# Cache rows copied in paced pieces, and the group norm folded into the scan, in a hybrid decoder kernel

## What was changed

Four edits:

1. POOL's three copies of the cache rows are gone. SP issues them as 32 pieces (`slid_rows`), one ahead of each of 32 consecutive split units from `split_at[5]` on, which is the second unit of FFN 0. For each sample: 120 rows, 504 rows, and twice 508 rows. At the end POOL also waits for `slid_done`.
2. The group norm's last step is done per chunk. Ahead of the scan DVE turns `BON` into (BON + bias) * G and `G` into weight * G, over all columns. `finish(n)` then multiplies R of one chunk with G and adds BON into `cat`. `finish(n-1)` stands at the end of DVE's work on chunk n, `finish(NCH-1)` after the loop, where `cat_ready` is signalled.
3. `spread_queries` for layer 0 moves ahead of the scan, to the same place. SP loads memory rows of pair 0 as soon as the new states are stored (POOL's stores now count in `states_stored`), those of pair 1 at `cat_ready`, ahead of the residual stream. The buffers of the queries and of pair 0 and 1 are placed elsewhere for that.
4. ACT loads the table set that holds both logarithm and exponential once, ahead of the scan.

```diff
+    CACHE_ROWS = [(g, b, r0, r1) for b in range(NB) for g, r0, r1 in ((0, 0, 120), (1, 0, 504), (2, 0, 508), (2, 508, 1016))]
@@ SP, layer0_inputs
+                sp.wait_ge(st_out, CM)
+                sp.wait_ge(states_stored, 16 * CM)
+                memory_rows(0, 0)
                 sp.wait_ge(st_t, CM + 1)
                 sp.wait_ge(cat_ready, 1)
+                memory_rows(0, 1)
                 sp.wait_ge(h_saved, 16)
                 sp.wait_ge(state_stored, 16)
                 sp.dma_start(flat(h), h_scratch).then_inc(h_back, 16)
-                for g in range(PAIRS):
-                    if g >= 2:
-                        sp.wait_ge(sm_t, MEM_VALUES[g - 2])
+                for g in range(2, PAIRS):
+                    sp.wait_ge(sm_t, MEM_VALUES[g - 2])
                     memory_rows(0, g)
@@ SP, the loop over units
+            def slid_rows(g, b, r0, r1):
+                sp.dma_start(O[10 + g][b, r0:r1].rearrange("l k h d -> l (k h d)"),
+                             I[f"cache_win_g{g}"][b, r0 + TS:r1 + TS].rearrange("l k h d -> l (k h d)")).then_inc(slid_done, 16)
+
             for n, (src, nk, w, _, parts) in enumerate(units):
                 if n in between:
                     between[n]()
+                if split_at[5] <= n < split_at[5] + len(CACHE_ROWS):
+                    slid_rows(*CACHE_ROWS[n - split_at[5]])
                 if n >= RING:
@@ POOL
-            pool.wait_ge(factors_ready, 1)
-
-            for name, o in (("cache_win_g0", 10), ("cache_win_g1", 11), ("cache_win_g2", 12)):
-                L = I[name].shape[1]
-                store(O[o][:, 0:L - TS].rearrange("b l k h d -> b (l k h d)"),
-                      I[name][:, TS:L].rearrange("b l k h d -> b (l k h d)"))
             pool.wait_ge(st_out, CM)
@@ ACT
             prepare(0)
+            nc.scalar.preload_act_table_set("natural_log_exp_and_others")
@@ DVE, ahead of the scan
+            spread_queries(att[0]["qs"][0], qmem[:, :, :]).then_inc(qs_ready, 1)
+            for c in range(CM):
+                v.scalar_tensor_tensor(BON[:, c, :], BON[:, c, :], vec[:, c, LNX_B:LNX_B + 1], G[:, c, :], ALU.add, ALU.mult)
+            for c in range(CM):
+                ins = v.tensor_scalar(G[:, c, :], G[:, c, :], vec[:, c, LNX_W:LNX_W + 1], None, ALU.mult)
+            link(ins)
             dve.wait_ge(s0_t, CM)
@@ DVE, the scan
+            def finish(n):
+
+                j = cols(order[n])
+                dve.wait_ge(turned_out, 4 * (n + 1) + (6 if n < NCH - 2 else 3 if n == NCH - 2 else 0))
+                link(v.tensor_tensor(R[:, :, j], R[:, :, j], G[:, :, j], ALU.mult))
+                return v.tensor_tensor(cat0[:, 0:CM, j], R[:, :, j], BON[:, :, j], ALU.add)
@@
                     centre(n)
+                    finish(n - 1)
             scale_outputs(NCH - 1)
-            dve.wait_ge(turned_out, 4 * NCH)
-            cat0 = att[0]["cat"]
-            for c in range(CM):
-                ins = v.tensor_scalar(R[:, c, :], R[:, c, :], vec[:, c, LNX_W:LNX_W + 1], vec[:, c, LNX_B:LNX_B + 1], ALU.mult, ALU.add)
-            link(ins)
-            link(v.tensor_tensor(flat(R), flat(R), flat(BON), ALU.add))
-            v.tensor_tensor(flat(cat0[:, 0:CM, :]), flat(R), flat(G), ALU.mult).then_inc(cat_ready, 1)
+            finish(NCH - 1).then_inc(cat_ready, 1)
```

More of the change, by code:

```diff
@@ L78 @@
 A_SQY, A_SQH = 0, BIG
-ATT = ({"cat": A_CAT, "p": 21888, "pt": 23936, "qs": 9600, "kt": 10112, "v": 12160},
-       {"cat": 18432, "p": 20736, "pt": 36352, "qs": 3456, "kt": 24832, "v": 29440, "k": 34048})
+ATT = ({"cat": A_CAT, "p": 21888, "pt": 23936, "qs": 39168, "kt": 10112, "v": (27648, 28672, 12160, 13184)},
+       {"cat": 18432, "p": 20736, "pt": 36352, "qs": 3456, "kt": 24832, "v": (29440, 30464, 31488, 32512), "k": 34048})
 A_K1 = (23808, 39424, 14208)
@@ L318, in trunk @@
             a["kt"] = [at(o["kt"] + i * 512, 2, MEMT) for i in range(4)]
-            a["kv"] = [at(o["v"] + i * 1024, 2, 512) for i in range(4)]
+            a["kv"] = [at(o["v"][i], 2, 512) for i in range(4)]
         kc, qc, vc = at(A_KC, CM, T), at(A_QC, CM, T), at(A_VC, CM, T)
@@ L341, in trunk @@
         k_dil = [rows_of(ATT[1]["k"]), [at(A_K1[0], 4, 256), at(A_K1[1], 4, 256), at(A_K1[2], 256)], rows_of(A_QC)]
-        v_dil = [rows_of(o) for o in (ATT[1]["v"], ATT[1]["v"] + 2304, A_VCLASS, A_QC + 2304)]
+        v_dil = [rows_of(o) for o in (ATT[1]["v"][0], ATT[1]["v"][0] + 2304, A_VCLASS, A_QC + 2304)]
         assert A_QC + 2 * 2304 + 256 <= A_MASKN and A_VCLASS + 2304 <= A_VS and A_K1[2] >= A_MASKN + PAIRS * 3 * NS
@@ L416, in trunk @@
         w_hi, w_lo, x_hi, x_lo = [sem(n) for n in ("w_hi", "w_lo", "x_hi", "x_lo")]
-        y_scaled, state_stored = sem("y_scaled"), sem("state_stored")
+        y_scaled, state_stored, states_stored = sem("y_scaled"), sem("state_stored"), sem("states_stored")
         kv_saved, kv_back, phase_a_stored = sem("kv_saved"), sem("kv_back"), sem("phase_a_stored")
-        out_done = sem("out_done")
+        out_done, slid_done = sem("out_done"), sem("slid_done")
         mkt_t, mkt_ready = sem("mkt_t"), sem("mkt_ready")
@@ L601, in _ @@
             pool.dma_start(O[9][0], shift_out[1:9, :]).then_inc(phase_a_stored, 16)
-            pool.wait_ge(factors_ready, 1)
-            for name, o in (("cache_win_g0", 10), ("cache_win_g1", 11), ("cache_win_g2", 12)):
-                L = I[name].shape[1]
-                store(O[o][:, 0:L - TS].rearrange("b l k h d -> b (l k h d)"),
-                      I[name][:, TS:L].rearrange("b l k h d -> b (l k h d)"))
             pool.wait_ge(st_out, CM)
             for c in range(CM):
-                store(O[8][0].rearrange("b (c h) v k -> (h v) b c k", h=2)[:, :, c, :], s0_raw[:, :, c, :])
+                pool.dma_start(O[8][0].rearrange("b (c h) v k -> (h v) b c k", h=2)[:, :, c, :],
+                               s0_raw[:, :, c, :]).then_inc(states_stored, 16)
             pool.wait_ge(st_out, CM + 1)
@@ L634, in _ @@
             pool.wait_ge(out_done, 16 * stores[0])
+            pool.wait_ge(slid_done, 16 * len(CACHE_ROWS))
         @block.tensor
@@ L1833, in _, with spread_queries @@
                         v.tensor_tensor(xt_all[j], bank6(4 * i + 2), xt_all[j], ALU.add).then_inc(inv_x, 1)
+            def spread_queries(dst, src):
+                link(v.memset(dst, 0.0))
+                for c in range(2):
+                    for i in range(2):
+                        hd = 2 * c + i
+                        ins = v.tensor_copy(dst[hp(i), :, c, hd * TS:(hd + 1) * TS],
+                                            src[hp(i), c, TP:T].rearrange("p (b t) -> p b t", b=NB))
+                return ins
+            spread_queries(att[0]["qs"][0], qmem[:, :, :]).then_inc(qs_ready, 1)
[4 more added lines that the diff above has]
+            link(ins)
             dve.wait_ge(s0_t, CM)
@@ L1866, in scale_outputs @@
                 v.tensor_tensor(on_buf[n % 2], o_centred, each(small[:, 30:36], HD), ALU.mult).then_inc(on_ready, 1)
+            cat0 = att[0]["cat"]
+            def finish(n):
[3 more added lines that the diff above has]
+                return v.tensor_tensor(cat0[:, 0:CM, j], R[:, :, j], BON[:, :, j], ALU.add)
             mask_batches(KK)
```

9 lines of the change are left out of this document (removed).

## What the kernel has to compute

```python
def rwkv7_layer(xn, shift0, S0, v_first, li, W):
    ...
    S, o = wkv7_scan(S0.astype(f32), rh, wh, kh, vh, kk, ah)
    mean = jnp.mean(o, axis=-1, keepdims=True)
    var = jnp.mean(jnp.square(o - mean), axis=-1, keepdims=True)
    o = ((o - mean) * lax.rsqrt(var + LNX_EPS)).reshape(B, T, MIX_WIDTH)
    o = o * W['a_lnx_w'][li].astype(f32) + W['a_lnx_b'][li].astype(f32)
    bonus = jnp.sum(rh * kh * W['a_r_k'][li].astype(f32), axis=-1, keepdims=True) * vh
    o = (o + bonus.reshape(B, T, MIX_WIDTH)) * g.astype(f32)
    return o.astype(xn.dtype), q_mem, S, v

def sample_sources(k_sh, v_sh, win_bufs):
    ...
    for g, buf in enumerate(win_bufs):
        L = buf.shape[1]
        ks = jnp.concatenate([buf[:, :, 0].astype(k_sh.dtype), k_sh[:, :, g]], axis=1)
        vs = jnp.concatenate([buf[:, :, 1].astype(v_sh.dtype), v_sh[:, :, g]], axis=1)
        srcs.append((ks, vs, L))
        bufs.append(jnp.stack([ks, vs], axis=2)[:, -L:])
    return srcs, bufs
```

## The kernel as it stood

| | us |
|---|---|
| three runs | 2134.75, 2135.13, 2150.99 |
| median | 2135.13 |
| profiled execution, its own time | 2153.79 |
| span in its trace | 2152.0 |
| PE busy | 1883.4 (88%) |
| DVE busy | 794.0 (37%) |
| ACT busy | 626.3 (29%) |
| mean granted TensorE clock | 0.926 of full |

### One profiled run, no edit

How to read it: one execution, slowest core, us unless ns; L and a number is a source line. 1 busy time by engine, 2 the same in 40 slices (tenths; PEclk the granted TensorE clock), 3 DMA queues, 4 the chain that set the end, 5 groups by cost and what they waited for, 6 DMA issues and landing times.

```text
span 2152.0 us, 39560 instructions
## 1 busy us (share of the span) xinstructions
PE 1883.4 (88%) x18300; PEld 1724.7 (80%) x18300; DVE 794.0 (37%) x1094; ACT 626.3 (29%) x1009; POOL 24.4 (1%) x40
## 2 busy tenths in 40 slices
PE   8999708988894799999999989957888899999996
PEld 6667507987793689999999979935646899999995
DVE  2546103432354425441443244354312544234422
ACT  4333002430252534112221142134543421222122
POOL 0000000000000000000000000010000000000000
PEclk9999859986797899999999999977998999999998
DMA  7211863000102221223331322034183132233111
GB/s 264 87 58 65 275 239 93 4 3 2 31 4 88 79 64 54 79 68 100 84 88 55 109 95 97 31 136 121 51 215 113 55 83 74 74 103 93 55 55 44
DMA packets 208676, 187.66 MB, mean 87 GB/s; under 512 B 13928, under 2 KB 199400, under 8 KB 207328
## 3 DMA queue, kind: packets, MB, share of 16 engines
q1 hardware_dynamic: 204416, 144.00, 22.8%
q0 software_dynamic: 4096, 41.13, 5.4%
HBM read 170.85 MB, written 41.13 MB: 99 GB/s over the span
## 4 chain that ended last, share of the span: by engine, by line
PE 58%; ACT 3%; DVE 3%; DMA 1%; issue 0%; POOL 0%; DVEq 0%; SPq 0%
PE banks L703 46%; PE banks L1220 3%; PE banks L676 2%; PE banks L990 2%; ACT arena L1471 1%; PE banks L1178 1%; PE banks L1087 1%; PE banks L1147 1%; PE banks L1105 1%; DMA out<-arena 0%; PE banks L1052 0%; POOL out L619 0%; DVE arena_r L2010 0%; DVE arena L2034 0%; ACT arena_r L1605 0%
## 5 line engine op out<-in xcount | busy, mean ns | idle before, releaser
L703 PE MATMUL banks<-arena_r 128*128 128x288 f32 x7440 | 1004.9, 297 | 12.9 <-DVE arena_r L2023 12.9
L703 PEld LDWEIGHTS banks<-arena_r 128*128 128x128 f32 x7440 | 998.5, 189 | 15.8 <-issue 13.1
L2010 DVE TENSOR_TENSOR arena_r<-ring,arena_r 128x2048 fp32r<-128x2048 f32 (+2 forms) x84 | 166.8, 1988 | 279.4 <-ACT arena_r L1605 279.4
L662 PE MATMUL banks<-arena,ring 128*128 128x288 f32 (+2 forms) x808 | 199.8, 409 | 72.4 <-issue 71.5
L662 PEld LDWEIGHTS banks<-arena,ring 128*128 128x128 f32 (+2 forms) x808 | 150.4, 187 | 120.3 <-issue 73.0
L1605 ACT ACTIVATE arena_r<-ring 128x2048 fp32r<-128x2048 f32 (+2 forms) x84 | 140.1, 1670 | 199.6 <-PE banks L703 199.5
L990 PE MATMUL banks<-consts,arena 128*128 128x128 f32 (+3 forms) x548 | 86.8, 306 | 80.9 <-DMA arena<-in_cache_mem 39.7
L990 PEld LDWEIGHTS banks<-consts,arena 128*128 128x128 f32 (+3 forms) x548 | 65.8, 159 | 105.0 <-issue 51.1
L1296 ACT ACTIVATE arena<-banks 128x576 f32<-128x576 f32 (+1 forms) x77 | 49.8, 648 | 301.9 <-PE banks L662 183.7
L835 PE MATMUL banks<-consts,arena 64*64 64x64 f32 x2256 | 105.7, 241 | 17.5 <-DVE arena L1866 8.5
L830 PE MATMUL banks<-arena 64*64 64x64 f32 x3312 | 114.3, 220 | 7.0 <-DVE arena L1825 3.1
(11 more groups left out here) (214 smaller groups left out, 1420.9 us busy)
## 6 DMA issues: line engine op xcount, KB each, us to landing
ring<-in_w_ffn_in SPq DMA_DIRECT2D x88, 512.0 KB, 5.0
ring<-in_w_ffn_out SPq DMA_DIRECT2D x32, 704.0 KB, 4.6
out<-in_cache_win_g POOLq DMA_DIRECT2D x1, 16256.0 KB, 103.6
ring<-in_a_w_in SPq DMA_DIRECT2D x10, 1024.0 KB, 5.0
arena<-in_cache_win_g SPq DMA_DIRECT2D x80, 128.0 KB, 6.1
arena<-in_cache_mem SPq DMA_DIRECT2D x16, 512.0 KB, 4.6
arena<-in_cache_win_g SPq DMA_DIRECT2D x16, 512.0 KB, 6.0
out<-in_cache_win_g POOLq DMA_DIRECT2D x1, 8064.0 KB, 56.7
```

Of the source, the lines that this page charges most:

```text
L662: last = mm(banks[0:m, s + a, 0:HALF], w[0:parts, k, c0:c0 + m], x[0:parts, k, a * HALF:(a + 1) * HALF], start=(k == 0), stop=(k == nk - 1))
L703: last = mm(banks[:, s + a, 0:HALF], w[i][:, k, c0:c0 + P], x[j][:, k, a * HALF:(a + 1) * HALF], start=(k == 0 and m == 0), stop=(k == nk ...
L2010: last = v.tensor_tensor(lo, ring[:, n % RING, 0:nk * w], hi.bitcast(F32), ALU.subtract)
```

## Timing with the edit

The kernel now needs 4.5% less time.

The changed kernel takes **2050.49 us** in the median of four runs (2044.04 to 2053.74). The kernel before, run beside it, takes 2143.06 (four runs, 2134.75 to 2154.74). The medians differ by 92.6 us. The ratio, which is not the quotient of the two medians (0.9568), is **0.9548**, with a 95% interval of 0.9503 to 0.9593, which is 97 us less, by the interval 87 to 107. The forecast was 94.4 less and, from a median before of 2135.13, a time of 2040.7; the time came out 9.8 longer, 7.9 of it because the median before is itself higher with its fourth run. The profiled execution took 2053.36 us, its span is 2051.6, against 2152.0.

A forecast was written before the change was run, and what follows sets the result against it. PE bounds the kernel, busy 88% of the span, apart from a 71.49 us wait for one weight load and a 21.48 us DMA wait. -73.2 + 0 - 19.8 - 1.4 = -94.4, from 2135.13 to 2040.7 us; range 2022 to 2070.

The forecast's parts named there:

- The hole: After PE's projections: the 71.5 us wait for the load of `a_g1` vanishes and 1.7 of clock returns, -73.2 us.
- The pieces: In FFN 0: 32 pieces cost nothing while the weight loads behind them land in time; 0, bounds 0 and +10 us.
- 18.8 us of room: In FFN 0's `w_ffn_out` part: 23.4 us from load issue to use, 4.6 for the load, against 6.5 per piece.
- The estimate of 3.2 us for a piece: In FFN 0: 16-run pieces get 16 engines, the old 8-run copies 8, so a piece takes about 3.2 us, not 6.5.
- Norm, queries, rows: At the scan's end: one `finish`, early queries and rows move the second pair's keys earlier, -19.8 us, between -15 and -22.
- Work ahead of the scan: Ahead of the scan: seventeen DVE instructions, 9.1 us, hidden in DVE's 16.15 us wait for PE to turn the states.
- Finish and tables in the chunks: Only the last chunk and very end gain: a 1.28 us load less, `finish` takes half back; -1.4, bounds 0 and -2.6.
- The rival that ACT paced the scan: In the scan's chunks: ACT set the pace, so seven chunks at 2.57 give 18 us more, 2023 us; chance 0.12.
- the clock's pattern from 465 to 578 us: From 465.40 to 578.10 us the granted clock was 0.65; another pattern is worth some 10 us either way.
- The other doubt: At the hole: the profiled execution's extra 18.7 us may lie there, making the gain 76 and the time 2060 us.
- The rival that the copies' cost comes back in FFN 0: In FFN 0: each piece holds back its following load and PE waits, 105 to 163 us, giving 2146 to 2204; chance 0.06.

The follow-up runs named there:

- experiment 1: The kernel before with only the cache copies changed to 32 pieces in FFN 0: 2081.63 us, ratio 0.9681.
- experiment 12: The changed kernel with the three whole copies on POOL, issued in FFN 0, instead of the pieces: 2120.95 us, ratio 0.9898.
- experiment 3: The changed kernel with all 32 pieces back to back on SP's queue ahead of FFN 0's second unit: 2094.76 us, ratio 0.9734.
- second profile: Profile of the changed kernel run again unaltered, on another occasion beside its variants: span 2064.9 us; median time 2055.02 us, ratio 0.9527.
- Experiment 2: The changed kernel with POOL's three whole copies back in their old place instead of the pieces: 2132.52 us, ratio 0.9903.
- Experiments 6 and 7: Besides experiment 6, the changed kernel with the norm's last step over all columns at the scan's end again: 2063.18 us, ratio 0.9558.
- experiment 6: The changed kernel with the memory rows of the first two pairs loaded behind h again: 2070.28 us, ratio 0.9593.
- experiment 5: The changed kernel without the one table load ahead of the scan, so each chunk's two loads return: 2061.51 us, ratio 0.9559.
- experiment 4: The changed kernel with pieces issued by POOL, five paced and 27 behind its store of h: 2085.16 us, ratio 0.9686.

## Afterwards

### Why the prediction was right, point by point

- **The hole, -73.2.** In the trace exactly 73.2; alone it gave 69 us by the ratio, 60 to 77 by its interval. Its cause, one load that crept beside three large copies, is shown by experiment 1, where it goes with them, and by experiment 12, where the same copies in another stage held up another load as long.
- **The pieces, 0.** Right: the row of FFN 0 is the same to 0.01 us. The argument was more careful than it had to be. It set a piece against the 18.8 us of room that a load has, but a load hardly meets a piece at all, since the next load is issued 11.8 us behind a piece in the median (7.7 or more, once 5.6), and a piece lands in 7.6 (priced at 6.5). That a load waits for what stands ahead of it in its own queue shows only in the lump of experiment 3, at 67.2 us. The estimate of 3.2 us for a piece (from the Trainium skill, DMA: Bandwidth & Descriptors, "Why a DMA increments its semaphore by 16 and not by 1") can't be read off a single landing, which took 7.6. But the rates agree with its rule: while the large 8-run copy ran with only held loads beside it (720 to 760 us of experiment 12) the DMA share was 0.49 to 0.55 at 210 to 236 GB/s; the lump of 16-run pieces (710 to 730 of experiment 3) had 1.02 to 1.04 at 336. By that rate a piece of 1.04 MB takes 3.1 us. The two also differ in their queue, so the number of runs isn't shown to be the only cause.
- **Norm, queries, rows, -19.8.** From 82.0 to 102.3 us of lead, 20.3, at the second pair's keys in the first profile; at `mix_out` 18.4 of it are left, and 20.2 in the second profile. Experiment 2 gives 21 for all that isn't the pieces. Experiments 6 and 7 show that both halves were needed. The prediction left out the wait for the stored state that experiment 6 laid open; it did no harm, because the changed kernel loads pair 1's rows ahead of it.
- **Work ahead of the scan, 0.** DVE's seventeen instructions took 8.4 us from 393.30 on, against the 9.1 summed up. But the cover was thinner than the prediction thought. It counted on the 16.15 us that the turns took in the one profile; at the upper clock they take 9.44, and the masks then waited for PE only 1.15 us:

```profile
402.85 3.70 DVE L1863 TENSOR_TENSOR arena<-arena,consts 128x512 f32<-128x512 f32 x6 [1.15 <-PE banks L842]
```

- **Finish and tables in the chunks, -1.4.** Measured 0.9, in the last chunk; the chunk period is 10.76, as said. The prediction counted a net 0.7 twice. It came once: 1.28 for the load less 0.36 for `finish`. The rival that ACT paced the scan (18 us more) is out by experiment 5.
- **What was not in the sum.** The first profile's span is 100.4 us shorter. The second, whose clock in the state turns was that of the kernel before, is 2152.0 - 2064.9 = 87.1 shorter. The forecast lies between. The prediction had allowed some 10 us either way for the clock's pattern from 465 to 578 us, and that is the size it had. That the total came so close is therefore part luck: which pattern an execution gets is worth some 9 us, more than the miss of 1.8 (94.4 against 92.6). The other doubt, that the median run's hole is shorter than the profiled one's, can't be read from a run without a trace, but nothing speaks for it: the runs lost 92.6 (medians) to 97 us (ratio), about as much as the traces.

The rival that the copies' cost comes back in FFN 0 was wrong for single pieces, but not as a mechanism: with the copies in one lump 40 us come back, with the old ones some 75. What decides is how much one load has ahead of it in its queue, or beside it on the other, against the work that the ring holds.

### What to carry to other kernels

A large copy from HBM to HBM is not free because its queue is another: here it held up a 512 KB load for a hundred microseconds, twice, in two stages. Cut it so that each piece and the load behind it land within the work that the buffers hold, and issue one piece per load. Here it then made no measurable difference in time on which of the two queues they went, nor (on SP's) whether they came by one, two or four. Before a wait is put on an in-order queue, look at what stands behind it: one store's wait turned 27 spread pieces into a lump that cost 30 us. When several waits fill a gap, taking one away can lay open another that it had hidden, as experiment 6 shows; price them together.

### What the runs showed of the hardware that was not expected

- The granted clock of one and the same instruction sequence fell at different places in different executions. The 192 transposes ran at 1.00 in seven profiles and at 0.50 in seven, in two profiles of one kernel both ways, and the choice is worth some 9 us by the scan's end. Both profiles that have the hole in them show 0.50, but so do five of the twelve without it; whether the hole bears on it stays open.
- In FFN 0 of experiment 4 the 2694 matmuls took 350.50 us in place of 359.45, at a granted clock of 1.00 in both. In the stretch 840 to 890 us (PE's busy time, instructions, clock, DMA share, GB/s) there first, and then in the changed kernel:

```profile
840.00:890.00 50.00, 50.00 (x387) 1.00 0.26 73
```

```profile
840.00:890.00 50.00, 50.00 (x377) 1.00 0.44 153
```

The DMA traffic doesn't explain it: the kernel before had a share of 0.31 in that stretch and the changed one 0.44, and both rows take 359.45 us. Of the 28 such rows in the fourteen profiles 26 last 359.44 to 359.46 us, this one 350.50, and FFN 1 of experiment 2 350.49. The cause stays open; it makes a difference of 9 us between executions.
